# Writing b_x and b_gate into PSUM in time order with a stepped output pattern

## The chip, the cores and the metric

The kernel runs on all eight cores of one Trainium2 chip. Each core takes one of the eight prompt sequences (2048 tokens) and 16 of the 128 decode rows, and no core talks to another. The metric is device time in microseconds of the slowest core.

## The reference

One layer of a hybrid decoder, D = 1024, depth 1. For each sequence:

```
u = rmsnorm(h); z = u @ w_in            # 5 x 1024 columns: a_val, a_glu, a_gate, b_x, b_gate
v = causal depthwise conv, 31 taps (a_val * sigmoid(a_glu)); layernorm; silu; * silu(a_gate)
xb = causal depthwise conv, 4 taps (b_x)
r = sigmoid(xb @ w_r + b_r); i = sigmoid(xb @ w_i + b_i)      # 8 heads of 128
a = exp(-8 r softplus(-lam)); h_t = a_t h_(t-1) + sqrt(1 - a_t^2) * i_t * xb_t
yb = h_t * silu(b_gate)
h = h + concat(v, yb) @ w_out; h = h + (p @ w_pe) * sigmoid(h @ w_pg); y = rmsnorm(h)
```

The last rows of both convolutions' inputs and the last h_t are outputs too. The 16 decode rows of a core go through the same layer with given states, in small products of 16 columns.

## The kernel before, in words

Features lie on partitions, time along the free dimension. The normalised input uT is [128, 8, 2048] in bf16: 8 blocks of input features by four tiles of 512 time steps. Within a tile of 512 the columns are in *phase order*: column r * 128 + q holds time 4q + r. That comes from how rows of x are loaded (`xtile`), and the 31-tap convolution (conv_a) wants it, as it contracts over four phases and 32 channels at once. Two views of a tile of 512 are used: `rq(ap)` splits it as (r q), `nat(ap)` as (q r) read in the order r, q, so a step of four elements.

The loop has 32 units u = 4c + nt: c is one of 8 blocks of 128 output features, nt one of four time tiles. In one unit TensorE issues, in this order (the order is written out by hand, and is the same list on each engine):

- b_x of the unit after, `bx(u + 1)`: 8 products of 128x512 (`inproj`, L401);
- `conv_b(u)`, the 4-tap convolution as products with diagonal matrices (L425, L427, L428), on the bf16 copy bxb of b_x;
- a_val and a_glu for one tile, 8 products each (L401);
- `conv_a` (L438, 9 products) and the layernorm sums of the unit before (L443, L444);
- the gates r and i (L451, L452), then b_gate, `("bg", u)`, 8 products (L401).

In units 0 to 3 the b_x product comes at the end of the unit, after the transposes of the next tile. In unit 4 and 5 to 7 conv_a runs twice. In units 28 to 31 there are no a_val and a_glu. PSUM has a ring of five banks for these groups: a group waits until the group five before it has been read out (`bank_free`). For conv_a of unit u + 1 that is b_gate of unit u, released by VectorE's L864; for b_gate it is a_val, released by L846.

ScalarE copies b_x from PSUM to bxb (L615), adds the bias to conv_b's result (L622, xb), takes the tanh of a_glu (L629), copies conv_a's result out (L639), takes the gate functions (L647, L649), the exponentials a (L653) and a^2 (L655), the tanh of b_gate (L661), and in every second unit the two square roots of L665.

VectorE's order in a unit is: bf16 copy of xb (L833); the GLU product (L846); in even units the LRU work of the two units before, twice L872 (the driving term b), L878 (the scan over 512 time steps), L881 (its last value), L886 (times the gate, into mixB in bf16); then the square and the bf16 copy of conv_a's result (L853, L855), L859 and L864. POOL makes conv_a's and conv_b's weight matrices (L1059, L1066). SP spreads v over partitions and gathers conv_a's results.

The scan must see time order. In the kernel before b_x, conv_b's result, the gates and b_gate are all in phase order, so L653 and L872 write their outputs with a step of four (`nat`) into time order, and L886 reads h with a step of four and the gate contiguously, and writes mixB in phase order. bxb holds four phases with one column of history each, so conv_b takes 7 products: one of all four phases, and for each shift d one of 4 - d phases and one of d phases that reaches one column back.

After the loop come the layernorm's end and the a_gate products (about 527 to 600 us of the span), then the output products and the embedding, row block by row block. mixB is read there in phase order, 128 columns at a time.

Of the kernel before, what the change touches and what calls it, by code (L numbers as in the profile page):

```python
# [8 lines left out]
BF16 = mybir.dt.bfloat16  # L9
AF = mybir.ActivationFunctionType  # L10
ALU = mybir.AluOpType
# [3 lines left out]
SEQ = 2048  # L15
NS = 16
KA = 31
KB = 4
EPS = 1e-6
TN = 512  # L20
# [8 lines left out]
D_HBR, D_HBI, D_S1, D_S2, D_T0, D_T1, D_T2, D_T3 = range(8)  # L29
# [36 lines left out]
def build_nc():  # L66
# [50 lines left out]
    def at(name, off, shape, dt=F32):  # L117
        return nc.alloc_sbuf_tensor_at(name, shape, dt, offset=off)

    def new(name, shape, dt=F32):  # L120
        n = 2 if dt == BF16 else 4
        for k in shape[1:]:
            n *= k
        off = end[0]
        end[0] += (n + 31) // 32 * 32
        return at(name, off, shape, dt)

    def news(n, name, shape, dt=F32):
        return [new(f"{name}{i}", shape, dt) for i in range(n)]

    o_u = end[0]
    uT = new("uT", [128, 8, SEQ], BF16)
    o_mb = end[0]
    mixB = new("mixB", [128, 8, SEQ], BF16)
# [7 lines left out]
    a2 = news(2, "asq", [128, TN])  # L142
    thi = news(2, "thi", [128, TN])
    aa = news(2, "aa", [128, TN])
    thg = news(2, "thg", [128, TN])
# [5 lines left out]
    vch = news(2, "vch", [128, 4, TN], BF16)  # L151
    T = news(2, "T", [128, 9, 128], BF16)
    w2_sb = new("w2_sb", [128, 32, 36], BF16)
    bxb = new("bxb", [128, 4, 1 + TN], BF16)
    diagB = news(2, "diagB", [128, KB, 128], BF16)
    wri = news(2, "wri", [128, 2, 128], BF16)
    o_end = end[0]
# [9 lines left out]
    stB = new("stB", [128, 8, 3])  # L167
# [82 lines left out]
    def dcol(i, c):  # L250
        return der[:, i, c:c + 1]
# [5 lines left out]
    def rq(ap):  # L257

        return ap.rearrange("p (r q) -> p r q", r=4)

    def nat(ap):

        return ap.rearrange("p (q r) -> p r q", r=4)
# [28 lines left out]
    with ExitStack() as es:  # L292
        def sem(name):
            return es.enter_context(nc.semaphore(name))
# [34 lines left out]
        p_zero, p_xn, p_T, p_dB, p_mul, p_smp = (sem("p_" + n) for n in ("zero", "xn", "T", "dB", "mul", "smp"))  # L329
# [3 lines left out]
        def slot_of(n):  # L333
            return ring[n % RING]

        def piece_in(n):
            return d_cast[n % RING], 16 * (n // RING + 1)
# [24 lines left out]
        def _(pe):  # L362
            def bank(key):
                n = len(groups)
                if n >= NBANK:
                    pe.wait_ge(*bank_free(groups[n - NBANK]))
                groups.append(key)
                bank_of[key] = psg[n % NBANK]
                return psg[n % NBANK]
# [21 lines left out]
            def inproj(j, nt, key, done):  # L391

                n = POS[j]
                c = j % 8
                pe.wait_ge(*piece_in(n))
                w = slot_of(n)
                ps = bank(key)
                for kc in range(8):
                    if n in (0, 1):
                        pe.wait_ge(v_uT, 8 * nt + kc + 1)  # L400
                    i = pe.matmul(ps[:], lhsT=w[:, kc * 128:(kc + 1) * 128], rhs=uT[:, kc, nt * TN:(nt + 1) * TN],  # L401
                                  start=(kc == 0), stop=(kc == 7))
                i.then_inc(done, 1)
                if nt == NT - 1:
                    sample_in(n, {0: M_AV, 1: M_AG, 3: M_BX, 4: M_BG}[j // 8] + c * NS)

            def sample_in(n, col):
                pe.wait_ge(v_uTs, 1)
                for kc in range(8):
                    i = pe.matmul(psM[:, col:col + NS], lhsT=slot_of(n)[:, kc * 128:(kc + 1) * 128], rhs=uTs[:, kc, :],  # L410
                                  start=(kc == 0), stop=(kc == 7))
                i.then_inc(e_sz, 1)
# [4 lines left out]
            def conv_b(u):  # L417
                c, nt = divmod(u, 4)
                dB = diagB[c % 2]
                pe.wait_ge(p_dB, c + 1)  # L420
                pe.wait_ge(a_bx, u + 1)
                pe.wait_ge(p_zero, 2)
                ps = bank(("cb", u))
                o = nt * 128
                pe.matmul(rq(ps[:]), lhsT=dB[:, 3, :], rhs=bxb[:, :, o + 1:o + 129], start=True, stop=False)  # L425
                for d in range(1, 4):
                    pe.matmul(rq(ps[:])[:, d:4, :], lhsT=dB[:, 3 - d, :], rhs=bxb[:, 0:4 - d, o + 1:o + 129], start=False, stop=False)  # L427
                    i = pe.matmul(rq(ps[:])[:, 0:d, :], lhsT=dB[:, 3 - d, :], rhs=bxb[:, 4 - d:4, o:o + 128], start=False,  # L428
                                  stop=(d == 3))
                i.then_inc(e_cb, 1)  # L430

            def conv_a(i_):
# [154 lines left out]
        def _(act):  # L587
# [18 lines left out]
            def bx_copy(u):  # L606
                c, nt = divmod(u, 4)
                act.wait_ge(e_bx, u + 1)
                ps = bank_of[("bx", u)]
                if nt == 3:  # L610
                    act.activation(out=stB[:, c, :], in_=rq(ps[:])[:, 1:4, 127:128].rearrange("p a b -> p (a b)"),
                                   func=AF.Copy).then_inc(a_stB, 1)
                if u >= 4:
                    act.wait_ge(e_cb, u - 2)
                act.activation(out=bxb[:, :, 1 + nt * 128:129 + nt * 128], in_=rq(ps[:]), func=AF.Copy).then_inc(a_bx, 1)  # L615

            def xb_bias(u):
                act.wait_ge(e_cb, u + 1)
# [23 lines left out]
            def gate_exp(u):  # L642
                c = u // 4
                act.wait_ge(e_r, u + 1)
                if u >= 2:
                    act.wait_ge(v_b2, u - 1)
                act.activation(out=a2[u % 2][:], in_=bank_of[("r", u)][:], func=AF.Tanh, scale=0.5, bias=dcol(D_HBR, c)).then_inc(a_thr, 1)  # L647
                act.wait_ge(e_i, u + 1)
                act.activation(out=thi[u % 2][:], in_=bank_of[("i", u)][:], func=AF.Tanh, scale=0.5, bias=dcol(D_HBI, c)).then_inc(a_thi, 1)  # L649
                act.wait_ge(a_thr, u + 1)  # L650
                if u >= 2:
                    act.wait_ge(v_hb, u - 1)
                act.activation(out=nat(aa[u % 2][:]), in_=rq(a2[u % 2][:]), func=AF.Exp, scale=dcol(D_S1, c),  # L653
                               bias=dcol(D_S1, c)).then_inc(a_a, 1)
                act.activation(out=a2[u % 2][:], in_=a2[u % 2][:], func=AF.Exp, scale=dcol(D_S2, c), bias=dcol(D_S2, c)).then_inc(a_a2e, 1)  # L655

# [142 lines left out]
        def _(dve):  # L799
# [67 lines left out]
            def lru(u):  # L867
                c, nt = divmod(u, 4)
                h = xb[u % 3]
                dve.wait_ge(a_a2, u + 1)  # L870
                dve.wait_ge(v_b1, u + 1)
                dve.scalar_tensor_tensor(out=nat(h[:]), in0=rq(thi[u % 2][:]), scalar=0.5, in1=rq(a2[u % 2][:]), op0=ALU.mult,  # L872
                                         op1=ALU.mult).then_inc(v_b2, 1)
                dve.wait_ge(v_b2, u + 1)
                dve.wait_ge(a_a, u + 1)
                if nt > 0:
                    dve.wait_ge(v_hst, u)
                dve.tensor_tensor_scan(out=h[:], data0=aa[u % 2][:], data1=h[:], initial=hst[:, u - 1:u] if nt > 0 else 0.0,  # L878
                                       op0=ALU.mult, op1=ALU.add).then_inc(v_hb, 1)
                dve.wait_ge(v_hb, u + 1)  # L880
                dve.tensor_copy(out=hst[:, u:u + 1], in_=h[:, TN - 1:TN]).then_inc(v_hst, 1)  # L881
                dve.wait_ge(v_thg, u + 1)
                if u == 4:
                    dve.wait_ge(e_uts, 1)
                    dve.wait_ge(a_sqx, 17)
                dve.scalar_tensor_tensor(out=rq(mixB[:, c, nt * TN:(nt + 1) * TN]), in0=nat(h[:]), scalar=0.5, in1=rq(thg[u % 2][:]),  # L886
                                         op0=ALU.mult, op1=ALU.mult).then_inc(v_mixB, 1)

            def center(n):
# [88 lines left out]
            for s in range(19):  # L978
# [24 lines left out]
                if s == 3:  # L1003
                    dve.wait_ge(e_srg, 1)
                    ps = bank_of[("srg",)]
# [38 lines left out]
        def _(pool):  # L1044
# [5 lines left out]
            def load_wri(c):  # L1050
                if c >= 2:
                    pool.wait_ge(e_i, 4 * (c - 2) + 4)
                pool.dma_start(out=wri[c % 2][:, 0, :], in_=w_r[:, c * 128:(c + 1) * 128]).then_inc(d_wri[c % 2], 16)
                pool.dma_start(out=wri[c % 2][:, 1, :], in_=w_i[:, c * 128:(c + 1) * 128]).then_inc(d_wri[c % 2], 16)
# [41 lines left out]
            for n in range(5, RING):  # L1096
                cast(n)
            load_wri(1)
            pool.memset(bxb[:, :, 0:1], 0.0).then_inc(p_zero, 1)
            pool.memset(vI[:, :, 0:8], 0.0).then_inc(p_zero, 1)  # L1100
            pre_rows(0)
            pool.wait_ge(d_id, 16)
# [42 lines left out]
            for c in range(8):  # L1145
                pool.tensor_tensor(out=sca_sb[:, c, :, :], in0=sca_sb[:, c, :, :],
                                   in1=wdw_sb[:, c, 0:30].unsqueeze(1).to_broadcast([128, NS, 30]), op=ALU.mult).then_inc(p_smp, 1)
# [194 lines left out]
```

## Time and profile before

| | us |
|---|---|
| median of the runs | 853.52 (852.16 to 854.89) |
| the profiled execution | 853.52 |
| its span, slowest core (core 2) | 852.0 |
| spans of the eight cores | 841.4 to 852.0 |
| TensorE busy | 667.3 |
| VectorE busy | 434.0 |
| ScalarE busy | 430.2 |
| POOL busy | 204.4 |

The span is from the first to the last instruction of the slowest core. A product's duration in a row goes from its start to its modelled end, so consecutive products overlap; how far apart they start is read from a merged row, which gives the count and the time of a run of them. "PEclk" is the TensorE clock that was granted, as a share of 2.4 GHz.

### The profile page before, as it was taken

The page shows a single profiled execution, that of the slowest core. Times are in us where ns is not written, and L with a number is a line of the kernel's source. Part 1 is how long each engine was busy: PE and PEld are TensorE (multiplying, and loading weights), DVE is VectorE, ACT ScalarE, POOL GpSimd, SP SyncE. Part 2 cuts the span into 40 slices and gives each one's busy share as a digit, 9 for nine tenths or more (in the row PEclk, how much of TensorE's full clock was granted, in tenths as well). Part 3 has the DMA queues.
Part 4 walks back from the last instruction along what each step waited for, and adds up shares of the span by engine and source line. Part 5 has one row for each costly group of instructions (what it writes and reads, how often), then busy time and mean ns, then how long its engine had stood idle before and what let it go on. Part 6 is the DMA issues. An engine that isn't in the chain of part 4 may idle for free.

```text
span 852.0 us, 11960 instructions; the slowest of 8 cores (841.4 to 852.0 us)
## 1 busy us (share of the span) xinstructions
PE 667.3 (78%) x3436; PEld 308.5 (36%) x3436; DVE 434.0 (51%) x607; ACT 430.2 (50%) x629; POOL 204.4 (24%) x192
## 2 busy tenths in 40 slices
PE   0745676777888898888998868488897799999983
PEld 0322343333334343343443423133443344444441
DVE  0233443454457565575655776575642545444444
ACT  3155625342555475654755557355631374444444
POOL 4522033130413124131241320165525000000000
PEclk9977979787989999999999988799999799999997
DMA  9950006031612535125351252551174023333111
GB/s 210 237 172 1 0 14 119 18 66 27 120 30 49 105 62 106 35 53 100 63 107 33 54 120 51 111 185 57 51 189 126 19 85 100 100 99 99 53 51 52
DMA packets 50750, 70.92 MB, mean 83 GB/s; under 512 B 13344, under 2 KB 34720, under 8 KB 49968
## 3 DMA queue, kind: packets, MB, share of 16 engines
q1 hardware_dynamic: 40640, 50.38, 20.0%
q0 software_dynamic: 10048, 19.78, 14.5%
q8 instruction: 31, 0.51, 0.2%
q14 instruction: 31, 0.25, 0.1%
HBM read 68.51 MB, written 17.66 MB: 101 GB/s over the span
## 4 chain that ended last, share of the span: by engine, by line
PE 43%; DVE 19%; issue 14%; ACT 8%; SPq 6%; DMA 6%; POOL 3%; DVEq 1%; ACTq 0%; POOLq 0%
PE psg L401 14%; PE psg L494 8%; DVE xb L872 6%; PE psg L517 6%; DVE xb L878 5%; PE psg L469 4%; PE psg L438 3%; SPq L1163 3%; DMA vI<-vch 3%; POOL xn L1076 2%; SPq L1243 2%; DMA xrow<-x_p 2%; DVE sqh L853 2%; PE psg L380 2%; ACT L629 1%
## 5 line engine op out<-in xcount | busy, mean ns | idle before, releaser
L401 PE MATMUL psg<-uT,ring 128*128 128x512 bf16 x1024 | 246.2, 393 | 3.6 <-DVE vch L846 3.6
L401 PEld LDWEIGHTS psg<-uT,ring 128*128 128x128 bf16 x1024 | 101.3, 101 | 128.9 <-issue 28.6
L1059 POOL TENSOR_TENSOR T<-maskb,w_sb 128x1152 bf16<-128x1152 bf16 x32 | 68.2, 2133 | 264.9 <-PE psg L438 264.9
L438 PE MATMUL psg<-vI,T 128*128 128x512 bf16 x288 | 76.9, 418 | 29.5 <-DVE thg L864 29.5
L517 PE MATMUL psg<-wpg_sb,h1T 128*128 128x512 bf16 (+1 forms) x272 | 64.2, 391 | 4.1 <-ACT h1T L706 3.0
L469 PE MATMUL psg<-uT,ring 128*128 128x512 bf16 x256 | 58.8, 378 | 10.0 <-DVE cvN L902 9.9
L380 PE MATMUL psg<-identb,xn 128*128 128x128 bf16 x128 | 16.3, 306 | 60.0 <-DVE xn L812 45.8
L494 PE MATMUL psg<-wo_sb,mixB 128*128 128x512 bf16 x256 | 60.5, 379 | 0.0
L494 PE MATMUL psg<-wo_sb,cvN 128*128 128x512 bf16 x248 | 58.7, 379 | 0.0
L853 DVE TENSOR_TENSOR sqh<-stage 128x512 bf16<-128x512 f32 x32 | 35.9, 1123 | 41.4 <-ACT stage L639 36.5
L639 ACT ACTIVATE stage<-psg,bdwi_sb 128x512 f32<-128x512 f32 x32 | 22.0, 688 | 69.0 <-PE psg L438 67.0
L647 ACT ACTIVATE asq<-psg,der 128x512 f32<-128x512 f32 x32 | 22.0, 686 | 64.5 <-PE psg L451 40.4
L438 PEld LDWEIGHTS psg<-vI,T 128*128 128x128 bf16 x288 | 29.0, 103 | 68.2 <-issue 41.2
L846 DVE SCALAR_TENSOR_TENSOR vch<-th,psg 128x512 bf16<-128x512 f32 x32 | 21.9, 684 | 57.4 <-ACT th L629 41.8
L1086 POOL TENSOR_TENSOR cvN<-cvN,rnat 128x512 f32<-128x512 f32 x32 | 41.2, 1290 | 40.0 <-DVE cvN L895 40.0
L833 DVE CAST xbh<-xb 128x512 bf16<-128x512 f32 x32 | 15.3, 478 | 66.5 <-ACT xb L622 66.5
L872 DVE SCALAR_TENSOR_TENSOR xb<-thi,asq 128x512 f32<-128x512 f32 x32 | 47.9, 1496 | 1.7 <-ACT asq L665 1.7
L691 ACT ACTIVATE h<-cvh 128x1024 bf16<-128x1024 f32 (+1 forms) x17 | 18.0, 1057 | 55.1 <-DVE cvh L909 55.0
L918 DVE SCALAR_TENSOR_TENSOR thp<-thp,psg 128x512 f32<-128x512 f32 (+1 forms) x34 | 23.2, 682 | 41.7 <-PE psg L528 22.0
L653 ACT ACTIVATE aa<-asq,der 128x512 f32<-128x512 f32 x32 | 42.2, 1318 | 2.0 <-DVE xb L878 1.3
L714 ACT ACTIVATE junkp<-cvh 128x1024 bf16<-128x1024 f32 (+1 forms) x17 | 18.0, 1057 | 49.3 <-DVE cvh L922 49.3
L1076 POOL TENSOR_SCALAR xn<-xrow,rstd 128x1024 bf16<-128x1024 f32 x8 | 25.1, 3150 | 71.8 <-DVE rstd L805 71.8
(176 smaller groups left out, 1082.6 us busy)
## 6 DMA issues: line engine op xcount, KB each, us to landing
ring<-w_in POOLq DMA_DIRECT2D x40, 256.0 KB, 7.5
xrow<-x_p SPq DMA_DIRECT2D x16, 512.0 KB, 24.6
cvN<-stage SPq DMA_DIRECT2D x128, 64.0 KB, 3.5
cvh<-x_p SPq DMA_DIRECT2D x16, 512.0 KB, 4.4
y_p<-cvh SPq DMA_DIRECT2D x16, 512.0 KB, 3.1
vI<-vch SPq DMA_DIRECT2D x128, 32.0 KB, 2.4
wscr<-w_out POOLq DMA_DIRECT2D x16, 256.0 KB, 4.9
wo_sb<-wscr SPq DMA_DIRECT2D x16, 256.0 KB, 10.0
```

Of the source, the lines that this page charges most:

```text
L401: i = pe.matmul(ps[:], lhsT=w[:, kc * 128:(kc + 1) * 128], rhs=uT[:, kc, nt * TN:(nt + 1) * TN], start=(kc == 0), stop=(kc == 7))
L438: i = pe.matmul(ps[:], lhsT=T[i_ % 2][:, dq, :], rhs=vI[:, g, dq:dq + TN], start=(dq == 0), stop=(dq == 8))
L469: i = pe.matmul(ps[:].rearrange("p (n q) -> p n q", q=128), lhsT=slot_of(32 + c)[:, kc * 128:(kc + 1) * 128], rhs=uT[:, kc, :].rearrange(" ...
L494: i = pe.matmul(ps[:R, :], lhsT=lhs, rhs=wo_sb[:, kc, hf * 512:(hf + 1) * 512], start=(kc == 0), stop=(kc == 15))
L517: i = pe.matmul(ps[:R, :], lhsT=h1T[s % 2][:, kc * 128:kc * 128 + R], rhs=wpg_sb[:, kc, hf * 512:(hf + 1) * 512], start=(kc == 0), stop=(k ...
L653: act.activation(out=nat(aa[u % 2][:]), in_=rq(a2[u % 2][:]), func=AF.Exp, scale=dcol(D_S1, c), bias=dcol(D_S1, c)).then_inc(a_a, 1)
L853: dve.tensor_tensor(out=sq16[:], in0=stage[i_ % 2][:], in1=stage[i_ % 2][:], op=ALU.mult).then_inc(v_sq, 1)
L872: dve.scalar_tensor_tensor(out=nat(h[:]), in0=rq(thi[u % 2][:]), scalar=0.5, in1=rq(a2[u % 2][:]), op0=ALU.mult, op1=ALU.mult).then_inc(v_ ...
L878: dve.tensor_tensor_scan(out=h[:], data0=aa[u % 2][:], data1=h[:], initial=hst[:, u - 1:u] if nt > 0 else 0.0, op0=ALU.mult, op1=ALU.add). ...
L1059: pool.tensor_tensor(out=T[i_ % 2][:].rearrange("p a (b c) -> p (a b) c", c=32), in0=maskb[:].unsqueeze(1).to_broadcast([128, 36, 32]), in ...
L1076: pool.tensor_scalar(out=xn16[t % 2 * 4 + r][:], in0=xrow[k][:], scalar1=rstd[:, k:k + 1], scalar2=None, op0=ALU.mult).then_inc(p_xn, 1)
L1086: pool.tensor_tensor(out=cvN[:, n, :], in0=cvN[:, n, :], in1=rnat[n // 8 % 2][:], op=ALU.mult).then_inc(p_mul, 1)
```

## The change

Time order now begins in PSUM. The products of b_x and b_gate write their 512 columns through `nat`, with a step of four fp32, so that the bank is in time order; all in-projection products get a four-part pattern. bxb becomes one run of 3 + 2048 columns, and conv_b four products of 512 columns, each one column further back. L615, L653 and L872 work on contiguous tiles. L886 reads h and the gate contiguously and writes its bf16 result to mixB in phase order: four neighbouring time steps go 128 elements apart.

```
-                    i = pe.matmul(ps[:], lhsT=w[:, kc * 128:(kc + 1) * 128], rhs=uT[:, kc, nt * TN:(nt + 1) * TN],
-                                  start=(kc == 0), stop=(kc == 7))
+                    i = pe.matmul(nat(ps[:]) if key[0] in ("bx", "bg") else rq(ps[:]), lhsT=w[:, kc * 128:(kc + 1) * 128],
+                                  rhs=rq(uT[:, kc, nt * TN:(nt + 1) * TN]), start=(kc == 0), stop=(kc == 7))
...
-                o = nt * 128
-                pe.matmul(rq(ps[:]), lhsT=dB[:, 3, :], rhs=bxb[:, :, o + 1:o + 129], start=True, stop=False)
-                for d in range(1, 4):
-                    pe.matmul(rq(ps[:])[:, d:4, :], lhsT=dB[:, 3 - d, :], rhs=bxb[:, 0:4 - d, o + 1:o + 129], start=False, stop=False)
-                    i = pe.matmul(rq(ps[:])[:, 0:d, :], lhsT=dB[:, 3 - d, :], rhs=bxb[:, 4 - d:4, o:o + 128], start=False,
-                                  stop=(d == 3))
+                o = 3 + nt * TN
+                for d in range(KB):
+                    i = pe.matmul(ps[:], lhsT=dB[:, 3 - d, :], rhs=bxb[:, o - d:o - d + TN], start=(d == 0), stop=(d == KB - 1))
...
-                act.activation(out=bxb[:, :, 1 + nt * 128:129 + nt * 128], in_=rq(ps[:]), func=AF.Copy).then_inc(a_bx, 1)
+                act.activation(out=bxb[:, 3 + nt * TN:3 + (nt + 1) * TN], in_=ps[:], func=AF.Copy).then_inc(a_bx, 1)
...
-                act.activation(out=nat(aa[u % 2][:]), in_=rq(a2[u % 2][:]), func=AF.Exp, scale=dcol(D_S1, c),
+                act.activation(out=aa[u % 2][:], in_=a2[u % 2][:], func=AF.Exp, scale=dcol(D_S1, c),
...
-                dve.scalar_tensor_tensor(out=nat(h[:]), in0=rq(thi[u % 2][:]), scalar=0.5, in1=rq(a2[u % 2][:]), op0=ALU.mult,
+                dve.scalar_tensor_tensor(out=h[:], in0=thi[u % 2][:], scalar=0.5, in1=a2[u % 2][:], op0=ALU.mult,
...
-                dve.scalar_tensor_tensor(out=rq(mixB[:, c, nt * TN:(nt + 1) * TN]), in0=nat(h[:]), scalar=0.5, in1=rq(thg[u % 2][:]),
+                dve.scalar_tensor_tensor(out=mixB[:, c, nt * TN:(nt + 1) * TN].rearrange("p (r q) -> p q r", r=4),
+                                         in0=h[:].rearrange("p (q r) -> p q r", r=4), scalar=0.5,
+                                         in1=thg[u % 2][:].rearrange("p (q r) -> p q r", r=4),
                                          op0=ALU.mult, op1=ALU.mult).then_inc(v_mixB, 1)
```

Besides, the declaration of bxb, its memset (three columns instead of one in each phase) and the copy of its last three columns to the state output follow the new layout. No wait and no queue is changed.

## Rows read from the trace of the kernel before

**Rows 1.** The page: busy time of the engines, and the clock in 40 slices.

```profile
PE 667.3 (78%) x3436; PEld 308.5 (36%) x3436; DVE 434.0 (51%) x607; ACT 430.2 (50%) x629; POOL 204.4 (24%) x192
...
PEclk9977979787989999999999988799999799999997
```

**Rows 2.** Windows by stage: busy us of each engine, clock, DMA share, GB/s.

```profile
0.00:140.00 140.00, 76.82 (x461) 41.60 (x462) 45.41 (x84) 64.47 (x100) 45.71 (x43) 0.88 0.45 105
140.00:230.00 90.00, 62.82 (x287) 26.70 (x285) 41.25 (x50) 35.48 (x51) 24.37 (x19) 0.81 0.32 65
230.00:481.00 251.00, 218.40 (x1127) 99.85 (x1127) 155.30 (x197) 145.42 (x211) 67.88 (x67) 0.95 0.34 68
481.00:548.00 67.00, 44.18 (x208) 19.02 (x209) 43.77 (x55) 39.53 (x58) 12.73 (x15) 0.84 0.36 77
548.00:852.00 304.00, 265.08 (x1356) 121.32 (x1355) 148.23 (x223) 145.29 (x210) 53.69 (x49) 0.95 0.31 93
```

**Rows 3.** Timeline of TensorE, units 16 to 19: start, us, instruction, idle before.

```profile
336.29 0.38 PE L451 MATMUL psg<-xbh,wri 128*128 128x512 bf16 x1
...
337.38 3.61 PE L401 MATMUL psg<-uT,ring 128*128 128x512 bf16 x16 [0.50 <-DVE vch L846]
340.84 0.38 PE L425 MATMUL psg<-bxb,diagB 128*128 128x512 bf16 x1
...
341.56 0.33 PE L428 MATMUL psg<-bxb,diagB 128*128 128x384 bf16 x1
...
341.72 3.61 PE L401 MATMUL psg<-uT,ring 128*128 128x512 bf16 x16
348.35 2.11 PE L438 MATMUL psg<-vI,T 128*128 128x512 bf16 x9 [3.02 <-DVE thg L864]
...
373.49 3.79 PE L438 MATMUL psg<-vI,T 128*128 128x512 bf16 x9 [2.81 <-DVE thg L864]
```

**Rows 4.** Timeline of VectorE beside it, units 16 and 17.

```profile
336.55 0.69 DVE L846 SCALAR_TENSOR_TENSOR vch<-th,psg 128x512 bf16<-128x512 f32 x1 [2.97 <-DMA vI<-vch]
337.15 2.07 DVE L872 SCALAR_TENSOR_TENSOR xb<-thi,asq 128x512 f32<-128x512 f32 x1
339.47 1.28 DVE L878 TENSOR_TENSOR_SCAN xb<-aa,hst,xb 128x512 f32<-128x512 f32 x1 [0.24 <-DVE xb L872]
...
340.96 1.11 DVE L886 SCALAR_TENSOR_TENSOR mixB<-xb,thg 128x512 bf16<-128x512 f32 x1
341.97 1.10 DVE L872 SCALAR_TENSOR_TENSOR xb<-thi,asq 128x512 f32<-128x512 f32 x1
...
345.79 0.69 DVE L853 TENSOR_TENSOR sqh<-stage 128x512 bf16<-128x512 f32 x1
...
347.53 0.68 DVE L864 SCALAR_TENSOR_TENSOR thg<-thg,psg 128x512 f32<-128x512 f32 x1
```

**Rows 5.** Single lines: duration in ns, least/median/most, first and last start.

```profile
L872 DVE SCALAR_TENSOR_TENSOR xb<-thi,asq x32: 1054/1132/2643, 99.0 to 537.4; 128x512 f32<-128x512 f32 x32
...
L886 DVE SCALAR_TENSOR_TENSOR mixB<-xb,thg x32: 1051/1070/1116, 101.7 to 540.1; 128x512 bf16<-128x512 f32 x32
...
L859 DVE SCALAR_TENSOR_TENSOR thi<-thi,xb x32: 673/684/693, 51.1 to 528.0; 128x512 f32<-128x512 f32 x32
...
L653 ACT ACTIVATE aa<-asq,der x32: 1301/1320/1343, 50.9 to 527.8; 128x512 f32<-128x512 f32 x32
```

**Rows 6.** Groups by line and form: busy us, mean ns, idle before them.

```profile
L438 PE MATMUL psg<-vI,T 128*128 128x512 bf16 x288 | 76.9, 418 | 29.5 <-DVE thg L864 29.5
...
L655 ACT ACTIVATE asq<-asq,der 128x512 f32<-128x512 f32 x32 | 24.9, 778 | 0.0
```

**Rows 7.** Timeline of TensorE: units 4, 9 and 27.

```profile
154.92 5.42 PE L401 MATMUL psg<-uT,ring 128*128 128x512 bf16 x16
...
241.33 4.00 PE L438 MATMUL psg<-vI,T 128*128 128x512 bf16 x9 [3.05 <-DVE thg L864]
...
481.37 2.11 PE L438 MATMUL psg<-vI,T 128*128 128x512 bf16 x9 [2.83 <-DVE thg L864]
```

More of the change, by code:

```diff
@@ L153, in build_nc @@
     w2_sb = new("w2_sb", [128, 32, 36], BF16)
-    bxb = new("bxb", [128, 4, 1 + TN], BF16)
+    bxb = new("bxb", [128, 3 + SEQ], BF16)
     diagB = news(2, "diagB", [128, KB, 128], BF16)
@@ L610, in bx_copy @@
                 if nt == 3:
-                    act.activation(out=stB[:, c, :], in_=rq(ps[:])[:, 1:4, 127:128].rearrange("p a b -> p (a b)"),
-                                   func=AF.Copy).then_inc(a_stB, 1)
+                    act.activation(out=stB[:, c, :], in_=ps[:, TN - 3:TN], func=AF.Copy).then_inc(a_stB, 1)
                 if u >= 4:
                     act.wait_ge(e_cb, u - 2)
-                act.activation(out=bxb[:, :, 1 + nt * 128:129 + nt * 128], in_=rq(ps[:]), func=AF.Copy).then_inc(a_bx, 1)
+                act.activation(out=bxb[:, 3 + nt * TN:3 + (nt + 1) * TN], in_=ps[:], func=AF.Copy).then_inc(a_bx, 1)
             def xb_bias(u):
@@ L1098, in _ @@
             load_wri(1)
-            pool.memset(bxb[:, :, 0:1], 0.0).then_inc(p_zero, 1)
+            pool.memset(bxb[:, 0:3], 0.0).then_inc(p_zero, 1)
             pool.memset(vI[:, :, 0:8], 0.0).then_inc(p_zero, 1)
```

## The prediction

> **What bounds the kernel now.** I read the page first: TensorE is busy in 78% of the span, no other engine above 51%, and the slices of PEclk fall to 7 and 8 tenths in places [rows 1]. So TensorE is the fullest engine, but it is not full. Next the windows by stage [rows 2]: the 32-unit loop is where the b branch lives, and it has four parts. Units 0 to 3 (to about 140 us) run between transposes; units 4 to 8 (to 230 us) have TensorE at 62.8 of 90 us and a clock of 0.81; the steady part (230 to 481 us) has TensorE at 218.4 of 251 us, clock 0.95; units 28 to 31 end at 548 us. The last 304 us hold no line of the change.
>
> In the steady part two units repeat as a pair: nine pairs take 481.37 - 241.33 = 240.0 us, 26.7 us each [rows 7]. The timeline of TensorE in one pair shows the one large hole: after the 16 in-projection products of L401 that start at 341.72, conv_a of L438 starts at 348.35, 3.02 us late, released by DVE L864 [rows 3]. That release frees the PSUM bank of b_gate five groups earlier. The groups by line give 29.5 us of such idle time [rows 6]. The timeline of VectorE says why L864 is late [rows 4]: after L846 it runs the LRU work of two units, L872 at 337.15 to the start of L853 at 345.79, 8.64 us in one piece, and only then L853, L855, L859, L864. So a pair is a loop of two halves: TensorE's b_gate, b_x, conv_b and a branch beside VectorE's LRU pair, whichever is longer, and then a second unit in which TensorE alone sets the pace. In some pairs the clock is at its lower level after the hole: nine products of L438 then take 4.00 us instead of 2.11 [rows 3, 7]. The pair 348.35 to 373.49 has none of that and takes 25.14 us; the mean of 26.7 holds 1.5 us of lower clock.
>
> TensorE's own need in a pair is 25.14 - 2.81 (the hole at its end, rows 3) - about 0.2 of small waits = 22.1 us. That is 4.6 us under the mean pair.
>
> **The change, part by part.**
>
> VectorE L872, L886 and ScalarE L653 show what a step of four fp32 costs [rows 5, 6]. L872 with a stepped output takes 1.054 us at its least, L886 with one stepped input 1.070, L859, the same kind of instruction without a step, 0.684. L653 with a stepped output takes 1.320, L655 without 0.778. So one stepped operand costs 0.37 to 0.39 us on VectorE (1.54 to 1.56 times) and 0.54 us on ScalarE (1.70 times), per 512 columns.
>
> L872 loses its step: -0.37 us to -0.42 (1.10 at 341.97 against 0.68), 0.4 each, 0.8 us per LRU pair. The copy that takes 2.07 us at 337.15 carries another 1 us on top of its step, and I leave that. There are 16 LRU pairs, 12.8 us on VectorE.
>
> L886 trades a stepped input for a stepped output: bf16, 256 bytes from one element to the next, back after four. No row has that. Lower bound: no step cost at all, 0.68 (-0.39 each). Upper bound: twice the step cost on top of what it has, 1.07 + 0.78 = 1.85 us (+0.78 each). I take 1.07, no change, since L872 (stepped output) and L886 (stepped input) cost the same today. For 32 instructions the bounds are -12 and +25 us of VectorE time.
>
> A rule can be weighed here. The Trainium skill ("SBUF — State Buffer", the note on cachelines) says that SBUF has lines of 16 bytes and wants at least two hits on each. The fp32 steps of L872 and L653 are just 16 bytes, and the trace agrees with 1.5 to 1.7 times; by the rule the new bf16 output, which never hits a line twice running, costs about what the old step cost, so the sum would stay.
>
> L653 loses its step: 0.54 us x 32 = 17 us of ScalarE. ScalarE is busy 145 of 251 us in the steady part [rows 2], and the product that TensorE waits for is VectorE's. The next use of L653's result is the scan two units later. I count 0; were ScalarE on the path, it would give up to 0.54 per unit.
>
> conv_b: seven products (512, 384, 128, 256, 256, 128, 384 columns, 2048 in all) become four of 512. The seven occupy 340.84 to 341.72, 0.88 us [rows 3]; four at the L401 pitch of 0.216 (3.61 us for 16, less the tail of the last) take 0.86. Gain 0.02 us a unit: 0. The bx copy, the state copy and the memset keep their sizes: 0. The four-part patterns on the unstepped products: 0, as L425 writes in four parts today and takes 0.38 us.
>
> **The stepped PSUM write.** 8 products of b_x and 8 of b_gate in each of 32 units, 512 of them. TensorE makes no stepped write to PSUM anywhere before, so I bound it. Lower bound 0: the write pattern is free, as the four-part pattern is. Upper bound: the absolute surcharge of a step elsewhere, doubled, since 7 of 8 products add to what is there (+0.74 us from VectorE's 0.37, against 0.216 per product now). Between them: a ratio as on VectorE or ScalarE (1.55 to 1.70 times, +0.12 to +0.15 us), and the plain surcharge of 0.37. I take two times, +0.21 us, 0.43 us per product, a little over the nearest ratio; it is also what a product takes at the lower of the two clock levels (4.00 / 9 in rows 7), as if the write went at 1.2 GHz when the array makes columns at 2.4. At that lower level such a step then costs nothing.
>
> The Trainium skill ("PSUM — Partial Sum Buffer", Specifications) says that PSUM lines are 8 bytes, two fp32 values, and that a non-contiguous pattern slows matmuls significantly. No row here shows it; read as one line for each column instead of one for two, it would make each stepped product 0.43 us and the sum below the same.
>
> *Steady part.* A pair has 32 stepped products: 32 x 0.21 = 6.8 us. TensorE's need becomes 22.1 + 6.8 = 28.9 us. VectorE's chain ends at 8.64 - 0.8 + about 2.4 after L846, so L864 would start about 0.8 us sooner while the products it is waited for by come 3.4 us later: the hole of 3 us is gone, and with it the lower clock. What is late next is TensorE itself. 28.9 - 26.7 = +2.2 us a pair, over nine and a half pairs +21 us.
>
> *Units 4 to 8.* The 16 products after the gates take 5.42 us at mixed clock (154.92, rows 7); stepped at 0.43 they take 6.9, +1.4. The five units cost +1.4 to +3.4 each, 10 us in all, partly under VectorE's LRU pair; less 0.8 for each of two LRU pairs. I take +6, bounds 0 and +10.
>
> *Units 0 to 3.* b_gate's products stand before the transposes, which wait for VectorE and POOL: hidden. b_x of units 1 to 5 is followed by conv_b, which waits for its copy: 1.3 to 1.7 us each, +7, less one LRU pair of 0.8 and some cover: +5.
>
> *Units 28 to 31.* TensorE is busy 44 of 67 us, VectorE 44 [rows 2]; the last two LRU pairs stand bare: -2, against +2 of TensorE: 0.
>
> Sum: 21 + 6 + 5 + 0 = +32 us. On the profiled execution's span of 852.0 that is 884; its own time and the median of the runs are both 853.5, so the time would be 885.5, and I say 885. By its own bounds (1.8 to 2.2 times per product: a need of 27.6 to 30.4 us a pair; L886 up or down inside the slack of about 1 us that VectorE gets) 868 to 902.
>
> **Rivals.**
>
> *A. The stepped write is free.* Then VectorE's relief is all there is: 16 LRU pairs x 0.8 = -13 us, and, as the hole shrinks from 3.0 to 2.2 us, part of the 1.5 us of lower clock per pair goes too, say half: 9.5 x 0.75 = -7. 853.5 - 20 = 833. For it: nothing in the trace says that PSUM behaves as SBUF does. Against: every step seen costs.
>
> *B. The step costs 1.3 to 1.55 times.* TensorE's need is 22.1 + 32 x 0.06..0.12 = 24 to 26 us a pair, about the pair of today without the hole; the ends lose what VectorE gives. 843 to 860, say 850.
>
> *C. The step costs its absolute price, 0.37 us or more.* 22.1 + 11.8 = 33.9 us a pair, +7.2 x 9.5 = 68, and about 20 at the two beginnings: 853.5 + 88 = 941, and past 1000 at the doubled price. For it: a line access may have a fixed time. Against: at 2.7 times it would be worse than any step in the trace.
>
> *D. The write is free, but the scattered bf16 output of L886 is dear.* It stands in the LRU pair twice. From +0.4 us each it eats L872's relief; at 1.85 us the pair is 1.56 - 0.8 = +0.8 us longer, 16 x 0.8 = 12, and more lower clock: 868. It decides only where the write is free or nearly so.
>
> **How the numbers follow.** Main case 0.46, A 0.27, B 0.12, C 0.11, D 0.04. About 2% (17 us) is what a measurement of this kernel tells from no change. Faster by more than that, under 836.4: most of A, 0.19 of 0.27, and 0.02 of B: 0.21. Slower, over 870.6: 0.40 of the main case, C, 0.02 of D: 0.53. The rest, 0.26, is within: 0.08 of A, 0.10 of B, 0.06 of the main case, 0.02 of D. Range: the low end at 832 keeps over half of A and leaves out about 0.10; the high end at 908 leaves out C. The likeliest case's own range is 868 to 902.
>
> **What would show it.** The mean of L401 by form against the unstepped ones, and the length of 16 products of b_gate and b_x in a row (3.6 us now; 6.9 expected). conv_a's idle time for DVE L864 near 0 and PEclk of the steady part near 1.0. L872 at 0.68, L886 at 1.07, L653 at 0.78. Units 230 to 481 longer by some 20 us, the last 304 us unchanged. The prediction is wrong if the 16 products keep 3.6 us (then A or D, to be told by L886), or take over 8 (C).

## The result, and the profile after

The changed kernel takes 8.8% longer: the ratio to the kernel before is 1.088, interval 1.086 to 1.090. In some executions, of this kernel and of others here, the cores of one die or of both ran at a lower clock and took longer: the ratio and the 927 to 929 us of the changed kernel are those of the undisturbed executions, and where an experiment has too few of them the numbers below are of undisturbed cores, which the text names. The profiled execution took 929.3 us, its span is 927.8. The forecast was 885 with 832 to 908.

The page after, busy times and clock, against [rows 1]:

```profile
PE 760.0 (82%) x3340; PEld 319.0 (34%) x3340; DVE 463.8 (50%) x607; ACT 426.3 (46%) x629; POOL 205.0 (22%) x192
...
PEclk9977889797999999999999998969999799999998
```

TensorE is 93 us busier; VectorE, which was to be relieved, is 30 us busier, and the clock is higher. The windows by stage, cut at the same units as [rows 2] (columns as there):

```profile
0.00:160.00 160.00, 97.02 (x454) 44.27 (x454) 52.20 (x89) 64.95 (x102) 50.37 (x45) 0.88 0.44 99
160.00:270.00 110.00, 82.60 (x302) 31.22 (x303) 54.22 (x59) 38.19 (x56) 21.66 (x18) 0.87 0.24 47
270.00:543.00 273.00, 258.60 (x1035) 101.29 (x1034) 160.75 (x186) 139.01 (x203) 66.16 (x65) 1.00 0.34 60
543.00:612.00 69.00, 55.89 (x195) 20.23 (x193) 42.51 (x51) 34.01 (x49) 11.51 (x12) 0.91 0.35 62
612.00:928.00 316.00, 265.92 (x1356) 121.98 (x1356) 154.12 (x227) 150.14 (x219) 55.33 (x52) 0.94 0.34 92
```

Sharper cuts are the starts of conv_a. TensorE's timeline after, for the same two units as [rows 3] and for the ends of the steady part as in [rows 7]:

```profile
269.89 2.11 PE L435 MATMUL psg<-vI,T 128*128 128x512 bf16 x9 [1.36 <-DVE thg L860]
```

```profile
360.74 2.11 PE L435 MATMUL psg<-vI,T 128*128 128x512 bf16 x9 [1.12 <-DVE thg L860]
...
378.40 7.03 PE L401 MATMUL psg<-uT,ring 128*128 128x512 bf16 x16 [0.50 <-DVE vch L842]
385.22 1.07 PE L426 MATMUL psg<-bxb,diagB 128*128 128x512 bf16 x4
386.12 3.62 PE L401 MATMUL psg<-uT,ring 128*128 128x512 bf16 x16
391.09 2.11 PE L435 MATMUL psg<-vI,T 128*128 128x512 bf16 x9 [1.35 <-DVE thg L860]
```

```profile
542.82 2.11 PE L435 MATMUL psg<-vI,T 128*128 128x512 bf16 x9 [1.12 <-DVE thg L860]
```

From the start of the span to conv_a of unit 9: 269.9 us, before 241.3: +28.6. The nine pairs to conv_a of unit 27: 272.9 us, before 240.0: +32.9; a pair takes 30.33 us instead of 26.67. From there to the end: 385.0 us, before 370.6: +14.4. Together +75.8. Of the last 14.4, 9.3 fall before the first a_gate products (they start at 601.66, before at 530.93) and 5.1 behind them. Of these 5.1, 2.0 are a longer wait for VectorE's end of the layernorm (13.3 us against 11.3), which stands behind the last LRU pair, and 2.4 a longer wait near the end for L916 (11.8 against 9.4), which differs by as much between the cores of one execution.

The 16 products of b_gate and b_x take 7.03 us instead of 3.61, the four of conv_b 1.07, the 16 of the a branch 3.62 as ever. The hole before conv_a has not gone: 1.12 and 1.35 us, still released by VectorE. Its timeline, against [rows 4]:

```profile
377.56 0.69 DVE L842 SCALAR_TENSOR_TENSOR vch<-th,psg 128x512 bf16<-128x512 f32 x1 [4.43 <-DMA vI<-vch]
378.17 1.68 DVE L868 SCALAR_TENSOR_TENSOR xb<-thi,asq 128x512 f32<-128x512 f32 x1
380.09 1.28 DVE L874 TENSOR_TENSOR_SCAN xb<-aa,hst,xb 128x512 f32<-128x512 f32 x1 [0.24 <-DVE xb L868]
...
381.58 2.44 DVE L882 SCALAR_TENSOR_TENSOR mixB<-xb,thg 128x512 bf16<-128x512 f32 x1
383.64 0.89 DVE L868 SCALAR_TENSOR_TENSOR xb<-thi,asq 128x512 f32<-128x512 f32 x1
...
386.27 2.43 DVE L882 SCALAR_TENSOR_TENSOR mixB<-xb,thg 128x512 bf16<-128x512 f32 x1
388.32 0.90 DVE L849 TENSOR_TENSOR sqh<-stage 128x512 bf16<-128x512 f32 x1
...
390.27 0.68 DVE L860 SCALAR_TENSOR_TENSOR thg<-thg,psg 128x512 f32<-128x512 f32 x1
```

The LRU pair, 378.17 to 388.32, takes 10.15 us; it was 8.64. VectorE starts the next instruction before L882 has ended, so from start to start L882 holds it for 2.05 us, where L886 held it for 1.01; but the instruction behind takes 0.89 or 0.90 instead of 0.68. Both together make about 1.26 us for each L882, somewhat less than its duration alone suggests. The single lines, against [rows 5] (ns, least/median/most):

```profile
L868 DVE SCALAR_TENSOR_TENSOR xb<-thi,asq x32: 684/900/2239, 103.1 to 608.9; 128x512 f32<-128x512 f32 x32
```

```profile
L882 DVE SCALAR_TENSOR_TENSOR mixB<-xb,thg x32: 2431/2436/2446, 105.4 to 611.5; 128x512 bf16<-128x512 f32 x32
```

```profile
L649 ACT ACTIVATE aa<-asq,der x32: 809/814/822, 50.1 to 597.3; 128x512 f32<-128x512 f32 x32
```

L868 (L872 before) fell from 1.054 to 0.684 at its least, as forecast; its median fell by 0.23 only, from 1.132 to 0.900, as every second one stands behind an L882. L649 (L653 before) fell from 1.320 to 0.814, near the 0.78 forecast. L882 (L886 before) rose from 1.070 to 2.436 us: more than the upper bound of 1.85 that I gave it. And at a mixed clock the stepped products cost more than at the upper one. The b_x of unit 1, then the clock in that stretch:

```profile
57.54 4.67 PE L401 MATMUL psg<-uT,ring 128*128 128x512 bf16 x8
```

```profile
57.54:61.80 4.26, 4.26 (x10) 1.18 (x8) 0.81 (x2) 0.00 (x0) 0.00 (x0) 0.75 0.00 2
```

Eight products take 4.67 us, 0.58 each, at a granted clock of 0.75; the 16 of unit 4, at 0.82, take 8.49 us where they took 5.42 before [rows 7].

### The profile page after: what moved, and what is told of

Its sections match the earlier page's. It is cut to its first block, busy times and chain, and to the rows that moved or that the text cites. A ratio compares the mean times of both kernels' runs of the same rounds, so it can differ in the third digit from the quotient of the medians.

```text
span 927.8 us, 11768 instructions; the slowest of 8 cores (921.2 to 927.8 us)
## 1 busy us (share of the span) xinstructions
PE 760.0 (82%) x3340; PEld 319.0 (34%) x3340; DVE 463.8 (50%) x607; ACT 426.3 (46%) x629; POOL 205.0 (22%) x192
## 4 chain that ended last, share of the span: by engine, by line
PE 44%; DVE 18%; issue 16%; ACT 7%; SPq 7%; DMA 6%; POOL 2%; DVEq 1%; ACTq 0%; POOLq 0%
PE psg L401 18%; PE psg L491 7%; PE psg L514 5%; DVE xb L874 5%; DVE xb L868 4%; SPq L1161 4%; PE psg L466 3%; DMA vI<-vch 3%; PE psg L435 2%; POOL xn L1074 2%; DVE sqh L849 2%; PE psg L426 2%; SPq L1241 1%; PE psg L380 1%; DMA xrow<-x_p 1%
## 5 line engine op out<-in xcount | busy, mean ns | idle before, releaser
L401 PE MATMUL psg<-uT,ring 128*128 128x512 bf16 x1024 | 353.2, 516 | 3.6 <-DVE vch L842 3.6
L401 PEld LDWEIGHTS psg<-uT,ring 128*128 128x128 bf16 x1024 | 118.0, 117 | 204.1 <-issue 141.6
L882 DVE SCALAR_TENSOR_TENSOR mixB<-xb,thg 128x512 bf16<-128x512 f32 x32 | 78.0, 2438 | 0.1
L435 PE MATMUL psg<-vI,T 128*128 128x512 bf16 x288 | 67.3, 378 | 12.7 <-DVE thg L860 12.7
L466 PE MATMUL psg<-uT,ring 128*128 128x512 bf16 x256 | 60.0, 384 | 10.2 <-DVE cvN L900 10.2
L611 ACT ACTIVATE bxb<-psg 128x512 bf16<-128x512 f32 x32 | 19.2, 600 | 56.4 <-PE psg L401 56.4
L916 DVE SCALAR_TENSOR_TENSOR thp<-thp,psg 128x512 f32<-128x512 f32 (+1 forms) x34 | 23.2, 682 | 41.1 <-PE psg L525 21.4
L435 PEld LDWEIGHTS psg<-vI,T 128*128 128x128 bf16 x288 | 27.2, 97 | 47.0 <-issue 15.3
L440 PE MATMUL pss<-cvh,blkb 128*128 128x512 bf16 x32 | 12.9, 404 | 36.2 <-DVE cvh L851 36.2
```

The lines of the kernel that those rows point to most:

```text
L401: i = pe.matmul(nat(ps[:]) if key[0] in ("bx", "bg") else rq(ps[:]), lhsT=w[:, kc * 128:(kc + 1) * 128], rhs=rq(uT[:, kc, nt * TN:(nt + 1) ...
L435: i = pe.matmul(ps[:], lhsT=T[i_ % 2][:, dq, :], rhs=vI[:, g, dq:dq + TN], start=(dq == 0), stop=(dq == 8))
L466: i = pe.matmul(ps[:].rearrange("p (n q) -> p n q", q=128), lhsT=slot_of(32 + c)[:, kc * 128:(kc + 1) * 128], rhs=uT[:, kc, :].rearrange(" ...
L882: dve.scalar_tensor_tensor(out=mixB[:, c, nt * TN:(nt + 1) * TN].rearrange("p (r q) -> p q r", r=4), in0=h[:].rearrange("p (q r) -> p q r" ...
```

## The experiments

Two things had to be told apart: how much of the loss is the stepped product and how much is L886's scattered output, and what sets each price. "Edit of before" and "edit of after" name the kernel that the short diff changes. In the first five kernels some operation takes its columns in the wrong time order; the number and the size of the operations are those of the kernel that was edited.

**The step alone.** Edit of before:

```
-  pe.matmul(ps[:], ..., rhs=uT[:, kc, nt * TN:(nt + 1) * TN], ...)
+  pe.matmul(nat(ps[:]) if key[0] in ("bx", "bg") else rq(ps[:]), ..., rhs=rq(uT[:, kc, nt * TN:(nt + 1) * TN]), ...)
```

> The kernel before with one edit: the 512 products of b_x and b_gate write PSUM with the step of four; nothing else is moved, so the later operations take the columns in the wrong time order. Theory (two separate prices, the stepped product at 0.43 us and L886's scattered output at 2.44 us): TensorE needs 22.1 + 6.8 = 28.9 us a pair and is the longer side, VectorE keeps its 8.6 us LRU pair; steady pairs 29 to 29.5 us, nearly no hole before conv_a, whole kernel +40 to +48 us, 893 to 901. Rival (the stepped product makes the whole loss, the scattered output lies under it): +65 to +75 us, 918 to 928. The products at the lower clock tell a third thing: 0.43 us each if PSUM's own speed is the limit, 0.85 if the step costs two clocks of TensorE for each column.

Median of the cores of die 0: 897.1 us, against 847.8 before, +49; its slowest core takes 900.5, inside the 893 to 901 expected and far from the rival's 918. TensorE's timeline on core 1, conv_a of units 9 and 27:

```profile
263.33 2.11 PE L438 MATMUL psg<-vI,T 128*128 128x512 bf16 x9
```

```profile
523.93 2.11 PE L438 MATMUL psg<-vI,T 128*128 128x512 bf16 x9
```

260.6 us for nine pairs, 28.96 each, and no hole at either. TensorE's need is what I had worked out, 28.9. But conv_a of unit 9 is 22 us late, where the steady pairs add 20.6 in all.

**The scattered output alone.** Edit of before:

```
-  out=rq(mixB[...]), in0=nat(h[:]), in1=rq(thg[u % 2][:])
+  out=mixB[...].rearrange("p (r q) -> p q r", r=4), in0=h[:] and in1=thg[u % 2][:], both "p (q r) -> p q r"
```

> The kernel before with one edit: L886 reads h and the gate contiguously and scatters its bf16 output over the four phases of mixB, as in the changed kernel; its operands are then paired in the wrong order. Theory: 2.44 us for 1.07, twice in each LRU pair, which is the longer side here: +2.7 us a pair, 16 pairs, +44 us, plus some lower clock as the hole grows from 3.0 to 5.7 us: 895 to 905. Rival (hidden under TensorE): at most +15 us, 868.

Ratio 1.070 (1.066 to 1.075). The four runs take 910 to 915 us, more than the 895 to 905 expected; in the profiled one the cores with the highest clock, 0, 1, 6 and 7, take 896 to 902, some +50. On core 0 the pair takes 30.44 us, and the hole is what grew (core 0):

```profile
336.78 4.00 PE L438 MATMUL psg<-vI,T 128*128 128x512 bf16 x9 [5.37 <-DVE thg L864]
```

5.37 us instead of 3.02, and nine products at the lower clock behind it (4.00 us). Nothing hides the longer L886, and it brings more of the lower clock than I had added.

**Each price taken out of the changed kernel.** Edits of after, one each: `rq(ps[:])` for `nat(ps[:])`; `out=mixB[...], in0=h[:], in1=thg[u % 2][:]`, all contiguous; and both together.

> The changed kernel with the products of b_x and b_gate written without the step (phase order where time order is meant). Theory: LRU pair 8.6 - 0.8 + 2.7 = 10.5 us, the pair of units 28 to 28.8 us and a hole of 4.9 us: +28 to +38 us on the kernel before, 881 to 891. Rival (the step makes the whole loss): 853 or less.

> The changed kernel with L886 writing its output contiguously (time order where the output products want phase order). Theory: the step alone with VectorE relieved, TensorE bound at 28.9 us a pair, no hole: +35 to +43 us, 888 to 896; L886 at 0.68 us. Rival (the scattered output lies under the step): 920 or more, as the changed kernel.

> The changed kernel with both prices taken out: the products write without the step and L886 writes contiguously, so the column order is wrong in both places. What is left is what time order gives: L653 and L872 contiguous, L886 contiguous on all sides, conv_b in four products. Theory: the LRU pair is 0.8 + 0.8 us shorter than before (1.6 us), 16 pairs, -20 to -28 us with part of the lower clock: 825 to 833. Rival (VectorE's relief is worth nothing where TensorE sets the pace): 845 to 853.

| | median of the cores of one die, us | steady pair, us | conv_a of unit 9 at |
|---|---|---|---|
| before | 847.8 (die 0) | 26.67 | 241.3 |
| changed | 925.2 (die 0) | 30.33 | 269.9 |
| without the step | 880.4 (die 1) | 29.00 | 241.9 |
| without the scatter | 882.9 (die 0) | 28.92 | 258.6 |
| without either | 803.2 (die 0) | 23.59 | 234.5 |

Conv_a of unit 9 in the kernel without the step (core 4):

```profile
241.90 4.00 PE L435 MATMUL psg<-vI,T 128*128 128x512 bf16 x9 [4.77 <-DVE thg L860]
```

and in the kernel without the scatter (core 1):

```profile
258.63 2.11 PE L435 MATMUL psg<-vI,T 128*128 128x512 bf16 x9
```

From the last line of the table the scatter adds 77 us, the step 80, both together 122: 35 us of them lie beside each other, as the step is TensorE's time and the scatter VectorE's. Both rivals of the expectations (one price makes the whole loss) fall. Three of my numbers were off. Without the step the slowest core of die 1 takes 885 us, inside 881 to 891, but the pair 29.00 where I had 28 to 28.8. Without the scatter the slowest core of die 0 takes 886 us, just under the 888 I gave as the lower end. And without either it runs at 808 us, not 825 to 833: on core 4 every hole is 1.2 to 1.5 us and no product of L435 stands at the lower clock, where I had let only half of it go.

```profile
305.08 2.11 PE L435 MATMUL psg<-vI,T 128*128 128x512 bf16 x9 [1.21 <-DVE thg L860]
```

**What sets the prices.** Single operations behind the end of the kernel before, three to sixteen of each:

```
+  16 products each: out ps[:]; "p (q r) -> p r q" with r = 2, 4, 8; "p (r q) -> p q r" with r = 4;
+      runs of two and of four fp32; r = 4 with start=True; rhs read "p (r q) -> p q r"; rhs read with a step of four
+  3 products each on VectorE, 3 copies from PSUM each on ScalarE, out in bf16 or fp32, stepped or not
+  4 products contiguous, 4 with r = 4, after 46 us without a product
```

> The kernel before with a series of single operations behind its end, on scratch tiles: TensorE products of 512 columns with outputs of step 1, 2, 4, 8 and 128 fp32, in runs of two and four fp32, with no accumulation, and with the moving operand read in steps instead; the same two patterns again when the clock is low; VectorE L886-like products with stepped and scattered outputs in bf16 and fp32; ScalarE copies from PSUM with a stepped side. Theory (PSUM takes two neighbouring fp32 as one write): steps 2, 4, 8 and 128 take 0.43 us a product, runs of two and four 0.22, a product that starts anew (no accumulation) 0.43 too, and stepped reading of bf16 at 8 bytes 0.22; at the low clock stepped 0.85. Rival (the price is of accumulation, a read and a write of each place): the products without accumulation take 0.22. VectorE: if the partial 2-byte write is what costs, every stepped bf16 output is 2.4 us and the fp32 one with 512 bytes from element to element 1.07; if the long stride costs, bf16 with steps of 8 bytes is near 0.7 to 1.1 and both long strides are 2.4.

TensorE's timeline, in the order of the list:

```profile
873.56 3.62 PE L597 MATMUL psg<-wo_sb 128*128 128x512 bf16 x16
877.02 7.03 PE L599 MATMUL psg<-wo_sb 128*128 128x512 bf16 x16
...
897.58 7.07 PE L605 MATMUL psg<-wo_sb 128*128 128x512 bf16 x16
904.44 3.66 PE L607 MATMUL psg<-wo_sb 128*128 128x512 bf16 x16
907.94 3.62 PE L609 MATMUL psg<-wo_sb 128*128 128x512 bf16 x16
911.39 7.03 PE L611 MATMUL psg<-wo_sb 128*128 128x512 bf16 x16
918.22 14.02 PE L613 MATMUL psg<-wo_sb 128*128 128x512 bf16 x16
932.05 7.40 PE L615 MATMUL psg<-wo_sb 128*128 128x512 bf16 x16
985.62 1.86 PE L619 MATMUL psg<-wo_sb 128*128 128x512 bf16 x4 [46.17 <-DVE mixA L1126]
987.28 3.62 PE L621 MATMUL psg<-wo_sb 128*128 128x512 bf16 x4
```

The clock (the number behind the count of POOL) in four stretches of L613 and L615:

```profile
918.30:922.00 3.70, 3.70 (x6) 0.52 (x5) 0.00 (x0) 0.00 (x0) 0.00 (x0) 1.00 0.00 0
...
926.00:932.00 6.00, 6.00 (x8) 0.87 (x7) 0.00 (x0) 0.00 (x0) 0.00 (x0) 0.50 0.00 0
...
934.00:936.00 2.00, 2.00 (x6) 0.49 (x4) 0.00 (x0) 0.00 (x0) 0.00 (x0) 0.50 0.00 0
936.00:939.40 3.40, 3.40 (x8) 0.70 (x6) 0.00 (x0) 0.00 (x0) 0.00 (x0) 0.97 0.00 0
```

Contiguous, 16 products take 3.62 us. Steps of 2, 4, 8 and 128 fp32 all take 7.03 to 7.07, 0.43 each, whatever the step (L599 to L605; the middle two 7.07 each). Runs of two (L607, 3.66) and of four (L609) are free. Without accumulation the step costs the same (L611), so the read-modify-write rival falls. At the clock of 0.50 four contiguous products take 1.86 us and four stepped ones 3.62, 0.85 each: the price is two clocks of TensorE per column at either level (1024 clocks are 0.427 us at 2.4 GHz and 0.853 at 1.2), and not a fixed time. The Trainium skill ("PSUM — Partial Sum Buffer", Specifications) has 8-byte lines for PSUM, two fp32 values; the free runs of two and the doubled single ones agree. The same section of the Trainium skill says that any non-contiguous pattern slows matmuls significantly; the runs of two and of four are non-contiguous too and do not (3.66 and 3.62 against 3.62), and here the measurement decides. For the moving operand, read with 8 bytes from column to column, I had 0.22 us; it is 0.45 (L615), and with 256 bytes 0.86 (L613). And this price is no count of clocks: the clock fell from 1.00 to 0.50 within L613 and rose to 0.97 within L615, and the products started 0.86 and 0.45 us apart throughout.

VectorE, one instruction of each kind (bf16 out with steps of 8, 16 and 256 bytes; fp32 out with 512):

```profile
951.08 1.30 DVE L1126 SCALAR_TENSOR_TENSOR mixA<-thp,thp 128x512 bf16<-128x512 f32 x1
```

```profile
955.01 2.43 DVE L1126 SCALAR_TENSOR_TENSOR mixA<-thp,thp 128x512 bf16<-128x512 f32 x1
```

```profile
967.68 2.43 DVE L1126 SCALAR_TENSOR_TENSOR mixA<-thp,thp 128x512 bf16<-128x512 f32 x1
```

```profile
975.30 1.03 DVE L1126 SCALAR_TENSOR_TENSOR rnat<-thp,thp 128x512 f32<-128x512 f32 x1
```

Contiguous both dtypes take 0.69. A bf16 output takes 1.30 us with a step of 8 bytes, 2.43 with 16 and 2.43 scattered as in L882; the fp32 output with the longest stride of all takes 1.03. So it is neither the stride nor the width alone: a 2-byte element that is alone in its 16 bytes costs 2.3 times what a 4-byte one does there. (The first fp32 step, 16 bytes, takes 1.07.) ScalarE's copies show the same: 1.30 us (bf16, 8 bytes), 2.44 (bf16, scattered), 1.07 (fp32, 16 bytes). What in the write makes a 2-byte element dearer stays open.

**Turning b_x elsewhere.** If the price lies in the engine that writes in steps, another place may turn for nothing. Edits of after, both with b_gate in phase order and L886 as before: TensorE reads uT in time order for b_x; or ScalarE's copy L615 (L611 in after) reads PSUM as "p (r q) -> p q r" and writes bxb contiguously.

> The changed kernel with b_x turned into time order by reading: its products read uT in time order (256 bytes from column to column) and write PSUM contiguously; b_gate stays in phase order and L886 is as before the change. The output is the reference's. Theory, if a stepped read of the moving operand costs as the stepped write: 256 products at 0.43, 16 us x 0.21 x ... = 3.4 us a pair on TensorE against a hole of 3.0 - 0.8 = 2.2 us: within 10 us of the kernel before, 845 to 863. If the read is free: -10 to -17 us, 836 to 843.

> The changed kernel with b_x turned into time order by ScalarE's copy L615, which reads the phases from PSUM with a stride of 512 bytes and writes bxb contiguously; TensorE writes without a step, b_gate stays in phase order and L886 is as before the change. The output is the reference's. Theory: L872 and L653 keep their relief (0.8 us of the LRU pair), the copy costs 0.6 to 1.1 us on ScalarE, which has room: -10 to -20 us on the kernel before, 833 to 843. Rival (L615 with its stride is dear or late, conv_b waits for it): 853 or more.

> The kernel of the run in which ScalarE's copy turns b_x, with more rounds, to get an interval. Theory: 826 to 833 us, ratio 0.970 to 0.978, the hole before conv_a 1.5 to 2.5 us instead of 3.0.

The first takes 1013 us, far outside both numbers. In TensorE's timeline (core 3)

```profile
502.24 8.80 PE L401 MATMUL psg<-uT,ring 128*128 128x512 bf16 x16 [0.50 <-DVE vch L843]
...
512.53 5.34 PE L401 MATMUL psg<-uT,ring 128*128 128x512 bf16 x16
```

eight products of b_gate at 0.22 and eight of b_x at 0.86, with the tail of the last, make 8.80 us, and the 16 contiguous ones behind them take 5.34 instead of 3.6, as the clock had fallen to 0.5 by 511 us. My expectation had carried the price of the write over to the read. The second takes 828.6 us in the best of its first four runs (the others 840, 840 and 852), below the 833 to 843 expected. With more runs the median is 829.3, ratio 0.974 (0.973 to 0.976), and the hole is 2.0 to 2.3 us, both as expected then. The copy costs 0.588 us on average, and 0.590 in the kernel before: PSUM is read with a stride of 512 bytes for nothing. Conv_a of units 9 and 27 (core 6):

```profile
239.36 3.79 PE L435 MATMUL psg<-vI,T 128*128 128x512 bf16 x9 [2.24 <-DVE thg L862]
```

```profile
465.62 2.11 PE L435 MATMUL psg<-vI,T 128*128 128x512 bf16 x9 [2.03 <-DVE thg L862]
```

That is 25.14 us a pair, 1.53 less than before.

**Turning everything by reads.** Edit of the last kernel:

```
+  L661 tanh and L864 read b_gate from PSUM as "p (r q) -> p q r" and write thg contiguously
+  L886: out=mixB[...], in0=h[:], in1=thg[u % 2][:]
+  output products: lhs = mixB[:, kc - 8, tile].rearrange("p (q r) -> p r q", r=4)[:, r, :]
```

> The same, and b_gate turned as well: ScalarE's tanh and VectorE's L864 read it from PSUM with a stride of 512 bytes, L886 is contiguous on all sides and leaves mixB in time order, and the output products load their weights from mixB with a step of four bf16. The output is the reference's. Theory: L886 falls to 0.69 us, L864 stays at 0.69 if VectorE reads PSUM in steps as freely as ScalarE, and the stepped weight load hides under the products: a further 10 to 20 us off, 810 to 820. Rival 1 (VectorE's stepped PSUM read costs 1.05 us): 820 to 827. Rival 2 (the weight load in steps of 8 bytes goes from 0.10 to 0.2 us or more and is no longer hidden): the 256 mixB products at 0.25 us or more, up to +30 us, 845 or more.

811 us, ratio 0.953 (0.951 to 0.955), inside the 810 to 820 expected: the fastest kernel here that computes the whole layer. By line and form (busy us, mean ns, idle before; L887, L863 and L612 are the old L886, L864 and L615):

```profile
L491 PEld LDWEIGHTS psg<-wo_sb,mixB 128*128 128x128 bf16 x256 | 29.0, 113 | 26.7
...
L887 DVE SCALAR_TENSOR_TENSOR mixB<-xb,thg 128x512 bf16<-128x512 f32 x32 | 22.2, 693 | 0.1
...
L863 DVE SCALAR_TENSOR_TENSOR thg<-thg,psg 128x512 f32<-128x512 f32 x32 | 21.9, 684 | 13.4 <-ACT thg L659 13.4
...
L612 ACT ACTIVATE bxb<-psg 128x512 bf16<-128x512 f32 x32 | 18.8, 588 | 32.0 <-PE psg L401 32.0
```

L887, contiguous, is at 0.693; L863 reads PSUM in steps at its old 0.684; the stepped weight load is 113 ns for 98, under products of 216. So both rivals fall. The pair takes 23.59 us, the same as without either price.

## Why the prediction was wrong

It failed in one step of the sum above all, L886's new output, and in a second one beside it, the stepped product at the lower clock.

*L886's new output: the term was "no change", its upper bound +0.78 us.* Measured +1.37 each, 44 us of VectorE's busy time in all. I had priced the step by two rows in which the elements were fp32, and took the dtype for harmless; the probe shows that it is not (2.43 against 1.03 us). The bound "twice the step cost" was drawn around the wrong quantity. The changed kernel and the one without the scatter differ in L886 alone: 42 us, against 44 that the forecast missed (span 927.8 against 884). But without the scatter L886 is at 0.69, not at the 1.07 of the forecast, so the 42 us hold more than the error. The kernel with the step alone has L886 at 1.07 and L872 not yet relieved, and lies 28 us under the changed one (897.1 against 925.2). The kernel as forecast, with L886 at 1.07 and L872 relieved, was not run; it should lie between these two, and the error of this term between 28 and 42 us. The rule of 16-byte lines, in the Trainium skill's page "SBUF — State Buffer" (the note on cachelines), I read as "one line per element costs what one line per element cost before". For fp32 the probe agrees (1.07 and 1.03 us); for bf16 it does not, and at two hits a line, which that page of the Trainium skill calls full bandwidth, bf16 still takes 1.30 us instead of 0.69. Here the measurement decides.

*VectorE's slack.* With L886 at 1.07 the chain would have ended before TensorE asked for the bank. The kernel with the step alone shows it, with an unrelieved L872 even: no hole, 28.96 us a pair, where I had worked out 28.9. By the forecast's own numbers the slack was 3.4 + 0.8 - 3.0 = 1.2 us a pair. Two scattered outputs take 2 x 1.26 = 2.5, which leaves a hole of 1.3; measured are 1.1 to 1.4, and 30.33 a pair.

*The stepped product at the upper clock: right, 0.43 us.* So was the conclusion for the steady part, TensorE as the longer side, +2.2 us a pair by the step (28.96 and 28.92 measured). conv_b, the copies and the four-part patterns cost nothing, as forecast.

*The stepped product at the lower clock: "costs nothing" was wrong.* It doubles there as well, to 0.85 us. That hits units 0 to 8: the 16 products of unit 4 rose by 3.1 us, not 1.4, and the b_x of unit 1 by 2.2. For both beginnings I had 11 us, VectorE's relief included. Conv_a of unit 9 moved by 22 with the step alone and by 17 in the changed kernel without the scatter, which has the relief; so these two terms were 6 to 11 us too small. The rest of the 17.6 us that the forecast misses here (28.6 against 11), 7 to 11 us, is L886's.

*VectorE's relief: about right.* Rival A gave 20 us for it, with L886 left at 1.07. The kernel in which ScalarE's copy turns b_x is that case: 829.3 us against 852.1, a gain of 23, and 1.53 us a pair, where A had 0.8 for the LRU pair and 0.75 for half of the lower clock. The gain of 45 without both prices has L886 contiguous besides: 1.6 us off the LRU pair and all 1.5 us of the lower clock together make its 3.08 us a pair. So the kernel without the scatter, at 886 us on its slowest core of die 0, is near my 884 partly by luck: its beginnings are 6 us longer than forecast, and its end behind conv_a of unit 27 is 3.5 shorter, with an L886 cheaper than the one I had assumed.

*Units 28 to 31: 0 forecast, +9.3 measured.* It is L886 again: from conv_a of unit 27 to the first a_gate product the kernel before takes 49.6 us, the one with the step alone 51.6, which is the +2 forecast for TensorE, the changed one without the scatter 47.2 and the changed one 58.8. What follows the a_gate products' start kept its work and lost 5.1 us, where the forecast had nothing.

*The rivals.* A (the write is free) and B (1.3 to 1.55 times) fall with the first stepped row of the probe. C gave 941, near the result, for a reason that is false: the step does not cost its absolute price on TensorE. D had the right place, L886, but let it decide only where the write is free, and with a ceiling of 1.85 us. What was missing was the main case and D together: 28.9 us a pair on TensorE and a dear L886 on VectorE. I had treated them as alternatives, and they are two engines.

## What to carry to other kernels

A change of element order has to be paid by one side, and the sides differ widely: here a step in a PSUM write by TensorE cost two clocks a column, a lone bf16 in its 16 bytes 2.4 us per 512, and a stepped read of PSUM by ScalarE or VectorE nothing, so the turn belongs into an instruction that reads PSUM anyway. When an access pattern is priced by a row, the row must have the element width too, and not only the step. And where a loop has two engines of nearly equal length, two suspected costs on different engines are summed as one case, not listed as rivals.

## What I had not expected of the hardware

- The stepped write has its price in clocks: 0.43 us at a granted clock of 1.00, 0.85 at 0.50.
- A write of fp32 in runs of two, each run 32 bytes from the next, is as fast as a contiguous one (3.66 against 3.62 us for 16).
- The moving operand read in steps has a price in time, not in clocks: 0.45 us a product with 8 bytes between columns, 0.86 with 256, at the upper and at the lower clock alike.
- bf16 outputs have three prices per 512 elements: 0.6 to 0.7 us contiguous, 1.30 with 8 bytes from one to the next, and 2.4 with 16 or 256 bytes on VectorE and with 256 on ScalarE.
- Behind the two scattered bf16 outputs shown, the next VectorE instruction started 0.4 us before their end and took 0.2 us longer than elsewhere (0.89 and 0.90 against 0.68).
- TensorE's clock fell while it was busy without a break: in the 13.7 us of stepped reads it went from 1.00 to 0.50.
